# Products with stationary weights: long and short ones grouped by block

**Profiler page.** One profiled execution on the slowest core, in us unless ns is written; L12 is line 12 of the kernel. 1 busy time (PEld: TensorE's weight loads), 2 busy tenths in 40 slices (PEclk: granted clock), 3 DMA queues, 4 the chain that ended last, 5 costly groups with the idle time before them and its releaser, 6 DMA issues.

```text
span 2090.0 us, 27045 instructions
## 1 busy us (share of the span) xinstructions
PE 2066.4 (99%) x10886; PEld 1761.2 (84%) x10886; DVE 1416.5 (68%) x1589; ACT 887.2 (42%) x813; POOL 5.8 (0%) x10
## 2 busy tenths in 40 slices
PE   8999999999999999999999999999999999999997
PEld 7888888888888888888878888888888888888886
DVE  5445366867767677676786665786776777766768
ACT  4443434543434344344434554454343434434342
POOL 0000000000000000000000000000000000000000
PEclk9999999999999999999999999999999999999999
DMA  8664464755555655555545434566555555555552
GB/s 310 211 193 151 140 242 146 249 193 197 183 197 182 196 185 192 189 187 195 184 165 187 134 108 168 175 213 216 195 183 198 182 197 184 193 188 188 193 184 98
DMA packets 193915, 390.30 MB, mean 187 GB/s; under 512 B 6377, under 2 KB 8643, under 8 KB 192835
## 3 DMA queue, kind: packets, MB, share of 16 engines
q1 hardware_dynamic: 193571, 389.24, 55.8%
q10 hardware_dynamic: 288, 0.26, 0.0%
HBM read 387.12 MB, written 2.10 MB: 186 GB/s over the span
## 4 chain that ended last, share of the span: by engine, by line
PE 97%; DVE 2%; ACT 1%; DMA 0%; issue 0%; DVEq 0%; ACTq 0%
PE ps L1137 17%; PE ps L1140 17%; PE ps L1138 17%; PE ps L1150 13%; PE ps L1152 13%; PE ps L1151 13%; PE ps L1126 1%; PE ps L1493 1%; PE ps L1200 0%; PE ps L1476 0%; PE ps L1162 0%; PE ps L1127 0%; PE ps L1337 0%; PE ps L1469 0%; PE ps L1467 0%; PE ps L1466 0%
## 5 line engine op out<-in xcount | busy, mean ns | idle before, releaser
L441 ACT ACTIVATE w_hi<-raw 128x2048 fp32r<-128x2048 f32 x355 | 679.8, 1917 | 956.7 <-DMA raw<-ffn_w_in 519.9
L699 DVE TENSOR_TENSOR w_lo<-raw,w_hi 128x2048 fp32r<-128x2048 f32 x355 | 808.2, 2287 | 249.2 <-ACT w_hi L441 248.6
L1138 PEld LDWEIGHTS ps<-T,w_lo 128*128 128x128 f32 x3136 | 589.2, 188 | 138.3
L1137 PE MATMUL ps<-T,w_hi 128*128 128x512 f32 x1568 | 621.0, 396 | 0.0
L1140 PE MATMUL ps<-T,w_hi 128*128 128x512 f32 x1568 | 620.2, 396 | 0.0
L1138 PE MATMUL ps<-T,w_lo 128*128 128x256 f32 x3136 | 616.1, 278 | 0.0
L1137 PEld LDWEIGHTS ps<-T,w_hi 128*128 128x128 f32 x1568 | 297.7, 190 | 4.5 <-issue 3.7
L1140 PEld LDWEIGHTS ps<-T,w_hi 128*128 128x128 f32 x1568 | 293.8, 187 | 0.0
L1150 PE MATMUL ps<-w_hi,gT 128*128 128x512 f32 x672 | 261.5, 389 | 0.0
L1152 PE MATMUL ps<-w_hi,gT 128*128 128x512 f32 x672 | 261.4, 389 | 0.0
L1151 PE MATMUL ps<-w_lo,gT 128*128 128x512 f32 x672 | 261.4, 389 | 0.0
(11 more groups left out here) (135 smaller groups left out, 971.1 us busy)
## 6 DMA issues: line engine op xcount, KB each, us to landing
raw<-ffn_w_in SPq DMA_DIRECT2D x176, 1024.0 KB, 5.0
raw<-ffn_w_out SPq DMA_DIRECT2D x88, 1024.0 KB, 5.0
raw<-even_w_in SPq DMA_DIRECT2D x39, 1024.0 KB, 5.1
raw<-attn_w_qkv SPq DMA_DIRECT2D x20, 1024.0 KB, 5.2
raw<-even_w_out SPq DMA_DIRECT2D x16, 1024.0 KB, 5.1
raw<-attn_w_out SPq DMA_DIRECT2D x16, 1024.0 KB, 5.0
arena<-ln_gain SPq DMA_DIRECT2D x4, 1024.0 KB, 7.0
arena<-ln_bias SPq DMA_DIRECT2D x4, 1024.0 KB, 9.0
```

Source lines behind the costliest of these rows:

```text
L441: nc.scalar.activation(w_hi[:, s % RING], raw[:, s % RING], ACT.Copy).then_inc(hi_ready, 1)
L699: vec.tensor_tensor(w_lo[:, s % RING], raw[:, s % RING], w_hi[:, s % RING].bitcast(F32), ALU.subtract).then_inc(lo_ready, 1)
L1137: mm(ps[:, bank], w_hi[:, s % RING, k, c], T[:, t], start=first, stop=False)
L1138: ins = mm(ps[:, bank, 0:SEQ], w_lo[:, s % RING, k, c], T[:, t, 0:SEQ], start=False, stop=False)
```

**Timings so far.**

| | us |
|---|---|
| time, median of 3 runs (2089.02 to 2091.47) | 2091.2 |
| time of the profiled execution | 2091.75 |
| its span | 2090.0 |
| TensorE products busy (PE), of the span | 2066.4 (99%) |
| TensorE weight loads busy (PEld) | 1761.2 (84%) |
| VectorE busy (DVE) | 1416.5 (68%) |
| ScalarE busy (ACT) | 887.2 (42%) |
| granted TensorE clock | 0.997 of full speed |
| DMA, mean share of 16 engines; rate | 55.8%; 187 GB/s |

**Reference program.**

```python
for layer in range(DEPTH):                       # DEPTH = 2, D_MODEL = 2048, SEQ = 256
    if layer % 2 == 0:
        mix = retention_pool_mixer(x, even_w_in, pool_w, pool_scale, even_w_out)
    else:
        mix = swa_sink_attention(x, attn_w_qkv, attn_b_qkv, attn_sinks, attn_w_out)
    x = layer_norm(DEEPNORM_ALPHA * x + mix, ...)
    ffn = conv_glu_ffn(x, ...)
    x = layer_norm(DEEPNORM_ALPHA * x + ffn, ...)

def conv_glu_ffn(x, w_in, conv_w, conv_b, w_out):   # D_FF = 5632
    h = x @ w_in                                    # 2048 x 11264
    hc = causal_conv_3_taps(h, conv_w) + conv_b
    gate, val = jnp.split(hc, 2, axis=-1)
    return (gelu(gate) * val) @ w_out               # 5632 x 2048
```

**Patch.**

`turned_tile` is replaced by `turned_block`. With even kg a block runs its 16 long products first and then its 16 short ones; with odd kg the short ones come first. Waits for banks stay ahead of tiles 0 and 2 of the long products of kg = 0. The opening chunk (`start_chunk`) keeps its own order.

```diff
-            def turned_tile(s, kg, bank, j):
-                c = slice(P * j, P * j + P)
-                for k in range(GK):
-                    t = GK * kg + k
-                    first, last = kg == 0 and k == 0, kg == KG - 1 and k == GK - 1
-                    if k % 2 == 0:
-                        mm(ps[:, bank], w_hi[:, s % RING, k, c], T[:, t], start=first, stop=False)
-                    ins = mm(ps[:, bank, 0:SEQ], w_lo[:, s % RING, k, c], T[:, t, 0:SEQ], start=False, stop=False)
-                    if k % 2 == 1:
-                        ins = mm(ps[:, bank], w_hi[:, s % RING, k, c], T[:, t], start=False, stop=last)
-                return ins
+            def turned_block(s, kg, bank, waits=()):
+                def long_products():
+                    for j in range(TPC):
+                        if waits and j % 2 == 0:
+                            pe.wait_ge(*waits[j // 2])
+                        for k in range(GK):
+                            ins = mm(ps[:, bank + j], w_hi[:, s % RING, k, P * j:P * j + P], T[:, GK * kg + k],
+                                     start=kg == 0 and k == 0, stop=kg == KG - 1 and k == GK - 1)
+                    return ins
+                def short_products():
+                    for j in range(TPC):
+                        for k in range(GK):
+                            ins = mm(ps[:, bank + j, 0:SEQ], w_lo[:, s % RING, k, P * j:P * j + P],
+                                     T[:, GK * kg + k, 0:SEQ], start=False, stop=False)
+                    return ins
+                if kg % 2 == 0:
+                    long_products()
+                    return short_products()
+                short_products()
+                return long_products()
...
-                        for j in range(TPC):
-                            if kg == 0 and waits and j % 2 == 0:
-                                pe.wait_ge(*waits[j // 2])
-                            ins = turned_tile(s + kg, kg, bank + j, j)
-                        ins.then_inc(used, 1)
+                        turned_block(s + kg, kg, bank, waits if kg == 0 else ()).then_inc(used, 1)
```

More of the change, by code:

```diff
@@ L1275, in _ @@
                 if c < 4:
-                    for j in range(TPC):
-                        ins = turned_tile(s, kg, 4 * (c % 2) + j, j)
+                    ins = turned_block(s, kg, 4 * (c % 2))
                 else:
@@ L1504, in _ @@
                 ready(s)
[L1505 to L1513, removed]
+                waits = ()
+                if kg == 0 and c == 1:
+                    waits = ((added, TP_ODD + 1), (akv_ready, 1))
+                elif kg == 0 and c >= 2:
+                    waits = ((added, TP_ODD + 1 + 2 * (c - 1) + 1), (added, TP_ODD + 1 + 2 * (c - 1) + 2))
+                turned_block(s, kg, q_bank(c), waits).then_inc(used, 1)
                 if s == S_ODD_IN + KG:
```

**Effect.** Run time stayed within half a per cent, down by 0.2%.

| | before | after |
|---|---|---|
| time, median of 16 runs each, us | 2091.37 (2088.84 to 2092.61) | 2086.26 (2085.64 to 2089.36) |
| ratio, 95% interval | | 0.998 (0.9973 to 0.9987) |
| span of the profiled execution, us | 2090.0 | 2086.2 |
| granted TensorE clock | 0.997 | 0.997 |
| VectorE busy, us | 1416.5 | 1416.3 |

A forecast was written before the change was run, and what follows sets the result against it. TensorE, busy 99% of the span, was taken to bound the kernel. Order and waits summed to 0; a slight lean to like neighbours costing 1.5 ns a pair, 5 us, gave 2093 us, with 2079 to 2106 holding 8 times in 10.

The forecast's parts named there:

- lean to slower: Changed blocks: like neighbours might cost 1.5 ns a pair more than alternating ones, 5 us on 3,136 pairs; slower by over 0.2%: 0.33.
- TensorE bounds the kernel: Whole kernel: TensorE is busy 99% of the span; other engines matter only by making it wait; no product, load or byte goes.
- The bank waits cost nothing: Third-bank wait: 8 long products (1.9 us) run before it, not 16 mixed (2.8); the 1.23 us eviction ends first by 0.5.
- A long product costs 0.23 us and a short one 0.115 whatever its neighbour: Changed blocks: 16 long and 16 short products cost 5.6 us in either order, so the change sums to 0.
- The other side: Opening chunk's disturbances mask a price per change of kind; 4 ns a pair saved gives 12.5 us, 2079 us; faster by over 0.2%: 0.25.

**Why the prediction was wrong.**

The prediction was 2093 us, with 2079 to 2106 as its range and a lean to slower than the 2091.2 it started from. Measured: 2086.26 us, within the range but on the other side: 0.2% faster (ratio 0.998, 0.9973 to 0.9987).

**The main cause.** Where long products (512 columns) and short ones (256) follow each other, TensorE pays for the change of length; in long runs of one length it settles to 226.7 and 120 ns, 346.7 ns a pair. With kinds in twos the kernel before paid 3.3 ns for each of 1,568 rounds, 5.2 us; with blocks grouped and mirrored it pays 20 ns for each of 98 returns, 2.0 us. The traces show it directly: the changed products took 1093.9 us before and 1090.7 after, which is 3.1 of the 3.8 us that the span lost. With all of them 512 columns long, in the old order, each took 226.7 ns (7,253 for a block of 32), with no toll.

**TensorE bounds the kernel, and only the order matters.** Right. VectorE and ScalarE kept their busy time (1416.5 and 1416.3, 887.2 and 887.1 us).

**The bank waits cost nothing, as evictions still end before the third bank is wanted.** Right: TensorE has 0.0 us of idle time ahead of the long products after the change.

**A long product costs 0.23 us and a short one 0.115 whatever its neighbour, so the sum of the change is 0.** This step failed: the price depends on the neighbours, and a pair became 1 ns cheaper. Both figures were averages over a rhythm of eight products in which no neighbour was the same for long enough. The trace of before had a settled rate to hold beside them: the FFN output, whose products are all 512 columns long. Its timeline before:

```profile
1037.45 0.39 PE L1150 MATMUL ps<-w_hi,gT 128*128 128x512 f32 x1
1037.68 0.39 PE L1151 MATMUL ps<-w_lo,gT 128*128 128x512 f32 x1
...
1039.94 0.39 PE L1152 MATMUL ps<-w_hi,gT 128*128 128x512 f32 x1
```

Eleven products in 2.49 us are 0.2264 us each. The long ones of the changed blocks took 0.233, 3 per cent more for the same length. That showed that something there could be had. That short products would give part of it back, 120 instead of 115 ns, no row of before showed: 16 long ones of a block save 88 ns (means of 233.1 and 227.6), 16 short ones lose 72 (115.2 and 119.7), and 1 ns a pair is left (3.1 us over 3,136 pairs).

**The lean to slower: alternating pairs are 1.5 ns quicker than pairs in twos, so like neighbours are dear.** This step failed, and it set the sign. It took one stretch of the opening chunk for the price of alternation. An earlier stretch of the same chunk said otherwise; the timeline of before:

```profile
15.43 0.40 PE L1126 MATMUL ps<-T,w_hi 128*128 128x512 f32 x1
...
20.38 0.40 PE L1126 MATMUL ps<-T,w_hi 128*128 128x512 f32 x1
```

Fourteen pairs in 4.95 us are 0.354 us a pair. With strict alternation in all blocks, 178 of 196 blocks were slower than the settled rate, mostly at 353.3 ns a pair, and the kernel took 2103.81 us. The stretch that the prediction chose had the rarer, quick rhythm.

**The other side: each change of kind costs a few ns, and 4 ns a pair come back, 2079 us.** This rival had the sign and part of the reason, but not the size or the law. The cost isn't proportional to the number of changes: with runs of four, half as many changes as before, the kernel was slower than before (2096.85 us, ratio 1.0037); with runs of eight, a quarter as many, its time was level (ratio 1.0006) and its changed products took 1.9 us more. A return costs 3.3 ns in twos, 16.5 in fours (5,613 - 5,547 ns over four returns) and 20 from eight upward. Only where runs are long does their small number win: 16 and 16 without mirroring took 2.0 us off the changed products, the mirroring another 1.1.

**Rivals laid aside.** With every product going to another bank than its predecessor, in the same twos, the kernel took 2090.57 us (ratio 0.9999) and repeated the rhythm of before to the ns.

What stays open is why a change of length costs. The runs show that it hangs on length and on the place in the run, and not on banks, the change between the two weight buffers or the use of the same columns of T twice in a row. They don't show why the first five long products after short ones are dearer, nor why strict alternation, which changes length at every product, pays nothing in 18 blocks. Each product has a weight load of 0.19 us, longer than a short product's 0.12 and shorter than a long one's 0.23; whether this has a part in it was not tested.

The weight load of the next product starts as soon as a product starts, in either order. In the kernel before, a long product (L1140) and the weight load of the next one (L1137) both start at 1000.29 us. The timeline of the kernel after, around a change from long to short:

```profile
1005.09 0.61 PE L1138 MATMUL ps<-T,w_hi 128*128 128x512 f32 x2
...
1005.32 0.77 PEld L1146 LDWEIGHTS ps<-T,w_lo 128*128 128x128 f32 x5
1005.54 0.64 PE L1146 MATMUL ps<-T,w_lo 128*128 128x256 f32 x4
```

The second of the two long products starts at about 1005.32 us (0.227 after the first), and the first short one's weights start then as well, a product ahead. The Trainium skill, page "TensorE: Matmul & The Clock Gate", section "Step-by-step: what each phase is for", says that TensorE pulls a weight load ahead of matmuls in flight where their row groups don't conflict or the load goes to the background weight buffer; the trace agrees that loads are pulled ahead.

**What to carry to other kernels.**

In this kernel, where each matmul has its own weights, long runs of one length were the quickest of the orders tried, by 0.2%; short runs are no halfway house, as runs of four and eight cost more than twos did. Before costing a reordering from averages, look in the same trace for a stretch where the instruction stands among its like, and hold its start-to-start time beside the mixed one: 226.4 against 233 ns was there to be seen. Where the difference wanted is 1 ns in 350, one stretch is no evidence; take several, as the same code can run in two rhythms. Medians of whole runs can mislead at this size too, as executions with a brief fall of the clock took about 2 us more, over half of what the change brings: compare executions of like clock, or the same products in two traces.

**What the hardware showed that was not expected.**

- A settled product takes 226.7 ns with 512 columns and 120 ns with 256, at a granted clock of 0.997. The 256 columns between them take 106.7 ns, one column a cycle at the 2.4 GHz level; by that rate the columns are 213.3 and 106.7 ns, and 13.3 ns are left at either length. The Trainium skill, page "TensorE: Matmul & The Clock Gate", section "Wait — 56ns, not 53.3ns?", gives about 2.5 ns over the columns for back-to-back matmuls when warm, 215.7 ns for 512 columns; this case's traces show 226.7, and the measurement decides.
- Behind a run of short ones, the first five long products take 233, 236, 228, 233 and 231 ns before the rate settles; behind a run of long ones, the first two short ones take 113 and 119.
- Strict alternation has two rhythms with the same instructions, 346.7 ns a pair in 18 blocks and 353.3 in most others, and keeps to one for blocks on end.
- In some executions the clock falls in the middle of the kernel. In the profiled executions of the kernels before and after it was at half, the 1.2 GHz level, for 6.8 us, from 1096.5 and from 1093.9 us on, 1.5 and 1.1 us after the end of a stretch of 2.2 us in which TensorE started no product. With kinds in twos and another bank each time the same pause came and the clock stayed at the 2.4 GHz level. The same window of the kernel before and of that one (span; busy us of PE, PEld, DVE, ACT and POOL; granted clock; DMA share; GB/s):

```profile
1096.50:1103.30 6.80, 5.39 (x16) 4.20 (x15) 4.24 (x7) 2.99 (x3) 0.00 (x0) 0.50 0.00 0
1096.50:1103.30 6.80, 5.88 (x29) 4.50 (x30) 5.88 (x9) 3.11 (x4) 0.00 (x0) 1.00 0.18 29
```

- All products outside the changed ones took 978.7 to 980.1 us in the four traces with such a fall and 975.8 to 977.5 in the four without. The times fall in two groups to match: 20 executions of the kernel before took 2088.99 to 2089.62 us at a mean clock of 0.998 (four of them) and 2091.15 to 2091.92 at 0.996 or 0.997. The kernel after took 2085.64 to 2086.71 us in 11 executions at 0.998 or 0.999, and 2087.72 to 2089.36 in five below. So clock for clock the change brings 3 to 4 us, of which the changed products account for 3.1.
